# Residual spill issued by ScalarE instead of the sync queue, and the last output tile in three pieces

## The chip, the cores and the metric

The kernel runs on the eight cores of one Trainium2 chip. Every core runs the same program on its own share of the batch, and the cores do not talk to each other. The metric is the device time of one execution in microseconds, which the slowest core sets. A core has five engines that run their own instruction streams and meet at semaphores: TensorE (PE), VectorE (DVE), ScalarE (ACT), GpSimd (POOL) and SyncE (SP), whose stream here only issues transfers; it is called the sync queue below.

## The reference

One step of a one-layer decoder. A core handles one prompt sequence of 2048 tokens and 16 sample sequences of 8 tokens, 2176 tokens in all, with model width 1024.

```python
def layer(x, ...):
    h = rmsnorm(x, norm1_g)
    z = jnp.einsum('bsd,de->bse', h, w_in)                # 1024 -> 512 zx, 512 zg, 512 zp
    xc, new_lru_buf = causal_dwconv(zx, ...)              # 4 taps
    hl, h_last = rg_lru(xc, ...)                          # gates, then a linear recurrence in time
    lru_out = hl * jax.nn.gelu(zg)
    pool_out, new_pool_buf = pool_mixer(zp, ...)          # causal means over 2, 4, 8, 16 tokens
    x = x + jnp.einsum('bse,ed->bsd', concat([lru_out, pool_out]), w_out)
    h2 = rmsnorm(x, norm2_g)
    u = jnp.einsum('bsd,df->bsf', h2, ffn_up)             # 1024 -> 6144
    uc, new_ffn_buf = causal_dwconv(u, ...)               # 3 taps
    x = x + jnp.einsum('bsf,fd->bsd', jax.nn.gelu(gate) * val, ffn_down)   # 3072 -> 1024
    return x, ...
y = rmsnorm(layer(x), final_g)
```

`rmsnorm` is `x * rsqrt(mean(x * x) + EPS) * g` over the 1024 columns of a token.

## The kernel before

The program is written out by hand: each engine has a block whose loops give the order of its instructions, and every wait is a semaphore that is compared with a count (`q.wait_ge`). Nothing is reordered later.

The 2176 tokens are 17 tiles of 128 tokens (`NTILES`, index `j`); tile 3 holds the sample tokens. Work goes in three stages.

**Mixing.** Tokens go in five segments (`NSEG`, index `k`, `SEG_P` columns). A segment's tokens are normalised (`n1_sq` on ScalarE squares and sums, `rstd1` on GpSimd takes the reciprocal root in two small instructions, `n1_xn` on VectorE scales) and transposed into `H`; then TensorE runs `w_in`, ScalarE and VectorE the convolution (`conv_id`, `taps`), the gates and the recurrence, GpSimd the `forcing` terms, and TensorE `w_out` for the segment before it (`O_OF[k - 1]`, three or four tiles). For each of these tiles stand, one behind the other:

- VectorE `x1_add(j)`: x1 = x + w_out, written over the x tile in buffer `xb[j % 3]`;
- the sync queue `spill_x1(j)`: x1 to the scratch tensor `x1_d` ("x1s") in HBM, whence the last stage reads it again;
- ScalarE `n2_sq(j)`: squares of x1 with their sum; GpSimd `rstd2(j)`; VectorE `n2_xn(j)`; the sync queue `turn_n2(j)`, a transposing transfer into `H`;
- the sync queue `load_xb(j + 3)`: the x tile after next into the same buffer, which waits until the spill has landed (`out_x`) and `n2_xn(j)` is done.

The sync queue works these off in the order spill, transpose, load, tile by tile, among the loads and transposes of the coming segments. The last tile of a group is normalised in the next segment (`left_of`), except in the last: the spill of such a tile is issued in its own segment, its `n2_sq` stands behind the next segment's `conv_id`.

**Up.** 24 pairs of channel blocks by three ranges of tokens (`up_mm`, `up_id`, `up_taps`, `up_first`, `up_gelu`, `gate_mult`). The first four of these steps are interleaved with `w_out` of the last three tiles, 14 to 16.

**Down.** For each tile, 48 matmuls of 512 columns (24 per half of the 1024 outputs) into two PSUM banks, VectorE adds x1, ScalarE squares, GpSimd takes the reciprocal root (`rstd`), VectorE scales by it and by the gain `gfr`, and the sync queue stores y.

In the profile ScalarE's activations all carry line L998 (the helper `act`); `n2_sq` is told by its tile of 1024 columns, `sb_arena`. L484 is the spill, L489 `turn_n2`, L494 `turn_n1`, L474 and L480 the loads of x, L1256 `x1_add`, L1265 `n2_xn`, L1282 `taps`, L1407 the taps of up, L806 w_in, L915 and L909 up, L977 down, L1463 and L1466 the last add and scaling, L599 and L601 `rstd`, L571 the store.

Of the kernel before, what the change touches and what calls it, by code (L numbers as in the profile page):

```python
# [9 lines left out]
AF = mybir.ActivationFunctionType  # L10
ALU = mybir.AluOpType
# [7 lines left out]
EPS = 1e-6  # L19
# [48 lines left out]
def tile_row(j):  # L68

    return 128 * j if j < S_TILE else (SEQ if j == S_TILE else 128 * (j - 1))  # L70
# [19 lines left out]
class Eng:  # L90
# [22 lines left out]
    "a_uid", "a_ge", "a_ysq",  # L113

    "v_zero", "v_der", "v_n1xn", "v_zxs", "v_tap", "v_stap", "v_xcb", "v_f1", "v_f", "v_fs", "v_scan", "v_mix",
    "v_oh", "v_x1", "v_n2xn", "v_ut", "v_yadd", "v_yst",

    "p_set", "p_half", "p_n1r", "p_n2r", "p_yr", "p_gap", "p_pw", "p_a2", "p_f", "p_olc", "p_hc", "p_gm",
)
# [2 lines left out]
def build_program():  # L122
# [188 lines left out]
    number_up(1, 0)  # L311
    for pr, si in UP_ORDER[4:]:
        number_up(pr, si)
    for j in range(NTILES):
        use_two(("down", j), "v_yadd", j + 1)

    es = ExitStack()
    with es:
# [102 lines left out]
        wdc = H[:, :, 0:512]  # L421
        wdd = H[:, 0:WD_D, C_REST:C_REST + D]
        gfr = xa[:, 2, :]

        cd = Carver(0, NACC * 2 * LMAX + 128)
        xr = [cd.f32(D) for _ in range(3)]
# [39 lines left out]
        with nc.Block() as block:  # L466
            @block.sync
            def _(e):
# [7 lines left out]
                def load_xb(j):  # L476
# [1 line left out]
                        q.wait_ge(s["out_x%d" % (j % 3)], 16 * (j // 3))  # L478
                        q.wait_ge(s["v_n2xn"], j - 2)
                    e.dma_start(out=xb[j % 3], in_=x_rows(j)).then_inc(s["in_xb%d" % (j % 3)], 16)  # L480

                def spill_x1(j):
                    q.wait_ge(s["v_x1"], j + 1)
                    e.dma_start(out=x1_d[128 * j:128 * j + 128, :], in_=xb[j % 3]).then_inc(s["out_x%d" % (j % 3)], 16)  # L484

                def turn_n2(j):

# [26 lines left out]
                for k in range(NSEG + 1):  # L514
                    n1 = N1_OF[k + 1] if 0 < k < NSEG - 1 else ()
                    ahead = N1_OF[k + 2] if k + 2 < NSEG else ()
                    o = O_OF[k - 1] if k > 0 else ()
                    left = left_of(k)[1:] if 2 <= k < NSEG else ()
                    for j in n1[:2]:
                        turn_n1(j)  # L520
                    for j in ahead[:2]:
                        load_xa(j)
                    for j in left:
                        turn_n2(j)
                        load_xb(j + 3)
                    for j in n1[2:]:
                        turn_n1(j)
                    for j in ahead[2:]:
                        load_xa(j)
                    if k == NSEG - 1:  # L530

                        q.wait_ge(s["v_n1xn"], NTILES)
                        for r in range(2):
                            q.wait_ge(s["h1T%d" % r], h1_landed(NTILES - 1)[r])
                        e.dma_start(out=hc.rearrange("p a b c -> p (a b c)"), in_=stffn_d[:, :]).then_inc(s["in_stffn"], 16)
                    for j in o:
                        spill_x1(j)
                        if j == o[-1] and k < NSEG - 1:
                            continue
                        turn_n2(j)  # L540
                        if j + 3 < NTILES:
                            load_xb(j + 3)
# [22 lines left out]

                for j in range(3):
                    load_x1(j)
                for j in range(NTILES):
                    r = tile_row(j)
                    q.wait_ge(s["v_yst"], j + 1)  # L570
                    e.dma_start(out=y_d[r:r + 128, :], in_=yb[j % 2]).then_inc(s["out_y%d" % (j % 2)], 16)  # L571
                    if j + 3 < NTILES:
                        load_x1(j + 3)
                q.wait_ge(s["out_y0"], 16 * 9)
                q.wait_ge(s["out_y1"], 16 * 8)
                q.wait_ge(s["out_state"], 96)
                q.wait_ge(s["out_ffn"], 16)
# [2 lines left out]
            def _(e):  # L580
# [135 lines left out]
                for u in range(2, 3 * NPAIR):  # L716
# [25 lines left out]
                        for i in range(WD_C):  # L742
                            e.dma_start(out=wdc[:, 2 * i:2 * i + 2, :], in_=down_v[:, WD_A + WD_B + i, :].rearrange("p (h n) -> p h n", h=2)).then_inc(s["in_wdc%d" % (i // 2)], 16)
                    gate_mult(pr, si)
                for j in range(NTILES):
                    q.wait_ge(s["a_ysq"], j + 1)
                    rstd(2, j, "p_yr")

            @block.tensor
            def _(e):  # L750
# [218 lines left out]
                for pr, si in UP_ORDER[4:]:  # L969
                    up_mm(pr, si)  # L970

                def down_mm(bk, j, chunks):
                    for half in range(2):
                        for c in chunks:
                            if c >= WD_A + WD_B:
                                q.wait_ge(s["in_wdc%d" % ((c - WD_A - WD_B) // 2)], 32 if c < 24 - WD_D else 16)
                            ins = e.matmul(bk[:, half * 512:half * 512 + 512], lhsT=actT[:, c, j * 128:(j + 1) * 128],  # L977
                                           rhs=wd_of(c, half), start=(c == 0), stop=(c == 23))
                    return ins
# [5 lines left out]
                    down_mm(two(("down", j)), j, range(WD_A + WD_B))  # L985
                for j in range(4):
                    down_mm(two_of(("down", j)), j, range(WD_A + WD_B, 24)).then_inc(s["pe_down"], 1)
                for j in range(4, NTILES):
                    bk = two(("down", j))
                    q.wait_ge(s["p_gm"], up_no(NPAIR - 1, 1 if 128 * (j + 1) <= UP_C[2] else 2) + 1)  # L990
                    down_mm(bk, j, range(24)).then_inc(s["pe_down"], 1)

            @block.scalar
            def _(e):
                q = Eng(e)

                def act(out, in_, func, **kw):
                    return e.activation(out=out, in_=in_, func=func, **kw)  # L998
# [19 lines left out]

                def n2_sq(j):
                    q.wait_ge(s["v_x1"], j + 1)  # L1020
                    q.wait_ge(s["a_n1sq"], n1_done[0])
                    q.wait_ge(s["a_n2sq"], j)
                    n2_done[0] = j + 1
                    act(squares_out, xb[j % 3], AF.Square, scale=1.0 / 32.0, accum_out=stat(1, j, 0)).then_inc(s["a_n2sq"], 1)
# [194 lines left out]
                    up_id(pr, si, 1)  # L1219
                    before = (pr, si)  # L1220
                up_gelu(*before)
                for j in range(NTILES):
                    q.wait_ge(s["v_yadd"], j + 1)
                    if j == 1:

                        q.wait_ge(s["out_ffn"], 16)
                    if j >= 2:
                        q.wait_ge(s["out_y%d" % (j % 2)], 16 * (j // 2))
                    act(yb[j % 2], xr[j % 3], AF.Square, scale=1.0 / 32.0, accum_out=stat(2, j, 0)).then_inc(s["a_ysq"], 1)

            @block.vector
            def _(e):
# [227 lines left out]
                for j in range(NTILES):  # L1460
# [5 lines left out]
                    e.scalar_tensor_tensor(out=yb[j % 2], in0=xr[j % 3], scalar=stat(2, j, 2), in1=gfr, op0=ALU.mult,  # L1466
                                           op1=ALU.mult).then_inc(s["v_yst"], 1)
    return nc


# [106 lines left out]
```

## Time and profile before

| | us |
|---|---|
| runs of the kernel | 764.60, 863.71, 767.94 |
| median | 767.94 |
| the profiled execution | 766.71 |
| its span on the slowest core (core 3) | 765.1 |
| spans of the other cores | 757.2 to 763.8 |
| TensorE busy on core 3 | 709.0 (93%) |
| VectorE busy | 489.9 (64%) |
| ScalarE busy | 377.4 (49%) |
| GpSimd busy | 253.6 (33%) |

The profile is of one execution, on its slowest core; times in it count from the start of that core's span. The span is a little shorter than the time of the execution. The busy share is a mean over the three stages, which end at about 254 us (mixing, with the first up steps), 581 us (up) and 765 us (down).

### The profile page before, as it was taken

How to read it: one execution, taken by the hardware profiler on the slowest of the kernel's cores; microseconds unless marked ns; L12 is line 12 of the kernel's file. 1: busy time of each engine (PE TensorE's matmuls, PEld its weight loads, DVE VectorE, ACT ScalarE, POOL GpSimd, SP SyncE). 2: the span in 40 equal slices, each digit the busy share in tenths (PEclk: the TensorE clock that was granted, in tenths of full speed). 3: DMA queues.
4: the chain of work that ended last, by engine and by line, in shares of the span. 5: the costliest groups of instructions: out<-in, count | busy, mean ns of one | idle time of the engine just before them, and what ended most of it. 6: DMA issues, size and time to landing. Idle time of an engine off the chain costs nothing.

```text
span 765.1 us, 11382 instructions; the slowest of 8 cores (757.2 to 765.1 us)
## 1 busy us (share of the span) xinstructions
PE 709.0 (93%) x3720; PEld 355.7 (46%) x3720; DVE 489.9 (64%) x717; ACT 377.4 (49%) x617; POOL 253.6 (33%) x268
## 2 busy tenths in 40 slices
PE   1688799799889999999999999999999999999995
PEld 1234344344444455555555555555554444444442
DVE  3635969596888888878887878887884042222222
ACT  4289978687754555555555555555552011111011
POOL 6025071406074445425534434433435010000000
PEclk9999999999999999999999999999999999999999
DMA  9988196928995155415324214134028553233321
GB/s 198 145 275 166 29 237 140 247 74 168 214 256 152 49 84 84 62 21 83 47 38 56 31 27 56 14 42 56 3 54 168 123 192 111 83 111 111 110 83 55
DMA packets 77160, 81.40 MB, mean 106 GB/s; under 512 B 31247, under 2 KB 61583, under 8 KB 77086
## 3 DMA queue, kind: packets, MB, share of 16 engines
q1 hardware_dynamic: 41630, 56.13, 25.7%
q0 software_dynamic: 35472, 24.55, 23.3%
q8 instruction: 30, 0.49, 0.3%
q14 instruction: 28, 0.23, 0.1%
HBM read 79.30 MB, written 19.32 MB: 129 GB/s over the span
## 4 chain that ended last, share of the span: by engine, by line
PE 74%; DMA 6%; ACT 6%; issue 5%; DVE 5%; POOL 2%; SPq 1%; DVEq 0%; ACTq 0%; POOLq 0%
PE ps L915 35%; PE ps L977 23%; PE ps L909 10%; ACT sb_arena L998 5%; DMA sb_arena<-w_in 3%; PE ps L829 2%; PE ps L806 2%; DMA sb_H<-sb_arena 2%; DVE sb_arena L1346 1%; ACT L998 1%; DVE sb_arena L1407 1%; POOL sb_arena L662 1%; SPq L494 1%; POOL sb_stats L601 1%; DMA sb_vecs<-vecs 1%
## 5 line engine op out<-in xcount | busy, mean ns | idle before, releaser
L1407 DVE SCALAR_TENSOR_TENSOR sb_arena<-ps,sb_vecs,sb_arena 128x832 f32<-128x832 f32 (+4 forms) x384 | 284.7, 773 | 63.5 <-ACT sb_arena L998 53.3
L915 PE MATMUL ps<-sb_H,sb_xa 128*128 128x418 bf16 (+1 forms) x1536 | 274.6, 339 | 3.8 <-DMA sb_H<-sb_arena 1.9
L998 ACT ACTIVATE sb_arena<-ps,sb_vecs 128x512 f32<-128x512 f32 (+3 forms) x164 | 151.5, 925 | 161.6 <-PE ps L915 134.7
L915 PEld LDWEIGHTS ps<-sb_H,sb_xa 128*128 128x128 bf16 x1536 | 150.1, 98 | 126.5 <-issue 4.6
L998 ACT ACTIVATE sb_arena<-sb_arena 128x832 f32<-128x832 f32 (+5 forms) x118 | 98.8, 847 | 182.7 <-DVE sb_arena L1463 157.2
L644 POOL TENSOR_TENSOR sb_arena<-sb_arena 128x832 bf16<-128x832 f32 (+1 forms) x72 | 125.4, 1741 | 191.6 <-ACT sb_arena L998 156.9
L599 POOL TENSOR_SCALAR sb_stats<-sb_stats 128x1 f32<-128x1 f32 x51 | 15.3, 300 | 283.3 <-ACT sb_arena L998 282.2
L909 PE MATMUL ps<-sb_H,sb_xa 128*128 128x512 bf16 x384 | 86.6, 379 | 0.0
L1463 DVE TENSOR_TENSOR sb_arena<-ps,sb_arena 128x1024 f32<-128x1024 f32 x17 | 20.8, 1223 | 92.9 <-PE ps L977 92.9
L977 PE MATMUL ps<-sb_arena 128*128 128x512 bf16 x340 | 78.9, 379 | 0.0
L977 PE MATMUL ps<-sb_H,sb_arena 128*128 128x512 bf16 x340 | 77.8, 379 | 0.0
L806 PE MATMUL ps<-sb_H,sb_arena 128*128 128x451 bf16 (+4 forms) x320 | 66.8, 367 | 8.0 <-DMA sb_H<-sb_arena 4.9
L998 ACT ACTIVATE sb_arena<-ps 128x32 f32<-128x32 f32 (+7 forms) x160 | 51.4, 341 | 21.8 <-PE ps L829 15.8
L909 PEld LDWEIGHTS ps<-sb_H,sb_xa 128*128 128x128 bf16 x384 | 37.6, 98 | 43.6
L977 PEld LDWEIGHTS ps<-sb_H,sb_arena 128*128 128x128 bf16 x340 | 33.3, 98 | 40.1
L977 PEld LDWEIGHTS ps<-sb_arena 128*128 128x128 bf16 x340 | 33.3, 98 | 40.0
L806 PEld LDWEIGHTS ps<-sb_H,sb_arena 128*128 128x128 bf16 x320 | 32.4, 102 | 39.3 <-issue 13.6
L1466 DVE SCALAR_TENSOR_TENSOR sb_arena<-sb_arena,sb_stats,sb_xa 128x1024 f32<-128x1024 f32 x17 | 21.8, 1284 | 42.4 <-POOL sb_stats L601 42.4
L829 PE MATMUL ps<-sb_arena,sb_H 128*128 128x512 bf16 x136 | 34.2, 405 | 5.4 <-DMA sb_arena<-w_in 5.4
L601 POOL TENSOR_TENSOR sb_stats<-sb_stats,sb_mhalf 128x1 f32<-128x1 f32 x51 | 32.7, 642 | 7.6
L977 PE MATMUL ps<-sb_xa,sb_arena 128*128 128x512 bf16 x136 | 34.9, 379 | 0.0
L1282 DVE SCALAR_TENSOR_TENSOR sb_arena<-ps,sb_vecs,sb_arena 128x448 f32<-128x448 f32 (+1 forms) x48 | 27.7, 643 | 10.1 <-ACT sb_arena L998 10.1
(82 smaller groups left out, 509.8 us busy)
## 6 DMA issues: line engine op xcount, KB each, us to landing
sb_xa<-ffn_up POOLq DMA_DIRECT2D x24, 512.0 KB, 7.5
x1s<-sb_arena SPq DMA_DIRECT2D x17, 512.0 KB, 5.5
sb_arena<-x1s SPq DMA_DIRECT2D x17, 512.0 KB, 4.2
y<-sb_arena SPq DMA_DIRECT2D x17, 512.0 KB, 2.9
sb_xa<-xp SPq DMA_DIRECT2D x16, 512.0 KB, 6.2
sb_arena<-xp SPq DMA_DIRECT2D x16, 512.0 KB, 5.2
sb_arena<-ffn_down POOLq DMA_DIRECT2D x5, 512.0 KB, 9.7
sb_arena<-w_in POOLq DMA_DIRECT2D x2, 1024.0 KB, 28.0
```

The costliest lines, as they stand in the source:

```text
L601: e.tensor_tensor(out=stat(kind, j, 2), in0=stat(kind, j, 1), in1=mhalf[:, :], op=ALU.pow).then_inc(s[name], 1)
L644: e.tensor_tensor(out=actT[:, pr, c0:c0 + L], in0=acc_u[u % NACC][:, 0, 0:L], in1=acc_u[u % NACC][:, 1, 0:L], op=ALU.mult).then_inc(s["p_g ...
L806: ins = e.matmul(bk[:, 0:L + h], lhsT=w_in_bf[:, kc, m * 128:(m + 1) * 128], rhs=H[:, kc, col - h:col + L], start=(kc == 0), stop=(kc == 7))
L829: ins = e.matmul(bk, lhsT=H[:, kc, col:col + 128], rhs=w_in_bf[:, kc, 1024:1536], start=(kc == 0), stop=(kc == 7))
L909: ins = e.matmul(bk, lhsT=wt[:, kc, :], rhs=H[:, kc, 0:512], start=(kc == 0), stop=(kc == 7))
L915: ins = e.matmul(bk[:, SLOT_AT + n0 * i:SLOT_AT + n0 * i + UP_N[i]], lhsT=wt[:, kc, :], rhs=H[:, kc, c0 + n0 * i:c0 + n0 * i + UP_N[i]], s ...
L977: ins = e.matmul(bk[:, half * 512:half * 512 + 512], lhsT=actT[:, c, j * 128:(j + 1) * 128], rhs=wd_of(c, half), start=(c == 0), stop=(c = ...
L998: return e.activation(out=out, in_=in_, func=func, **kw)
L1282: e.scalar_tensor_tensor(out=o_, in0=i_, scalar=vcol(V_CW, j * 4 + c), in1=o_, op0=ALU.mult, op1=ALU.add).then_inc(s["v_tap"], 1)
L1407: e.scalar_tensor_tensor(out=o_, in0=i_, scalar=vcol(V_FCW, a * 48 + ch), in1=o_, op0=ALU.mult, op1=ALU.add).then_inc(s["v_ut"], 1)
L1463: e.tensor_tensor(out=xr[j % 3], in0=two_of(("down", j))[:, :], in1=xr[j % 3], op=ALU.add).then_inc(s["v_yadd"], 1)
L1466: e.scalar_tensor_tensor(out=yb[j % 2], in0=xr[j % 3], scalar=stat(2, j, 2), in1=gfr, op0=ALU.mult, op1=ALU.mult).then_inc(s["v_yst"], 1)
```

## The change

Two parts. In the first, the sync queue no longer issues the spill; ScalarE issues it in `n2_sq(j)`, behind its wait for `x1_add(j)` and ahead of the square. All that stands around the spill in the sync queue closes up. In the second, the last tile of the down stage is worked in three pieces of columns, 512, 256 and 256 (`Y_PIECES`), each with its matmuls, its own add, square and gain multiplication; GpSimd adds the three partial sums, and the scaling by the reciprocal root and the store are made in two halves. The third piece has PSUM banks of its own (`Y_BANKS`).

On ScalarE, at the first up steps, this stands in a row before: the first and the second `ACTIVATE` with `sb_stats` are the squares of tiles 14 and 15, the third that of tile 16; the others are `up_id` (832 or 512 columns from `ps`), its copies of 32, and gelu (from `sb_arena`).

```order
L998 ACTIVATE sb_arena<-ps,sb_vecs 128x832
L998 ACTIVATE sb_arena,sb_stats<-sb_arena 128x1024
L998 ACTIVATE sb_arena<-sb_arena 128x832
L998 ACTIVATE sb_arena,sb_stats<-sb_arena 128x1024
L998 ACTIVATE sb_arena<-ps,sb_vecs 128x512
L998 ACTIVATE sb_arena<-ps 128x32
L998 ACTIVATE sb_arena<-ps,sb_vecs 128x512
L998 ACTIVATE sb_arena<-ps 128x32
L998 ACTIVATE sb_arena,sb_stats<-sb_arena 128x1024
```

And now, from the same `up_id` on; the line of `act` is L1030, that of the spill L1053:

```order
L1030 ACTIVATE sb_arena<-ps,sb_vecs 128x832
L1053 DMA x1s<-sb_arena 128x1024
L1030 ACTIVATE sb_arena,sb_stats<-sb_arena 128x1024
L1030 ACTIVATE sb_arena<-sb_arena 128x832
L1053 DMA x1s<-sb_arena 128x1024
L1030 ACTIVATE sb_arena,sb_stats<-sb_arena 128x1024
L1030 ACTIVATE sb_arena<-ps,sb_vecs 128x512
L1030 ACTIVATE sb_arena<-ps 128x32
L1030 ACTIVATE sb_arena<-ps,sb_vecs 128x512
L1030 ACTIVATE sb_arena<-ps 128x32
L1053 DMA x1s<-sb_arena 128x1024
L1030 ACTIVATE sb_arena,sb_stats<-sb_arena 128x1024
```

A transfer to `x1s` stands ahead of each of the three squares; the order of the activations is as it was.

On the sync queue, around the load of the FFN state (`stffn`) in segment 4, before (L480 loads x, L484 spills, L489 transposes):

```order
L484 DMA x1s<-sb_arena 128x1024
L489 DMA_TRANSPOSE sb_H<-sb_arena 128x8x128
L480 DMA sb_arena<-xp 128x1024
L535 DMA sb_arena<-stffn 128x1536
L484 DMA x1s<-sb_arena 128x1024
L489 DMA_TRANSPOSE sb_H<-sb_arena 128x8x128
L480 DMA sb_arena<-xp 128x1024
```

And now (L492 loads x, L497 transposes):

```order
L497 DMA_TRANSPOSE sb_H<-sb_arena 128x8x128
L492 DMA sb_arena<-xp 128x1024
L543 DMA sb_arena<-stffn 128x1536
L497 DMA_TRANSPOSE sb_H<-sb_arena 128x8x128
L492 DMA sb_arena<-xp 128x1024
L497 DMA_TRANSPOSE sb_H<-sb_arena 128x8x128
```

The spills are gone; what was around them keeps its order.

The diff, without the numbering of one more pair of banks, the new semaphore's name, the store's final count, and the loops over the tiles of down, which now end one tile earlier:

```diff
+Y_PIECES = ((0, 512), (512, 768), (768, 1024))
+Y_BANKS = ((0, 0), (0, 512), (1, 0))
...
-                def spill_x1(j):
-                    q.wait_ge(s["v_x1"], j + 1)
-                    e.dma_start(out=x1_d[128 * j:128 * j + 128, :], in_=xb[j % 3]).then_inc(s["out_x%d" % (j % 3)], 16)
...
                     for j in o:
-                        spill_x1(j)
                         if j == o[-1] and k < NSEG - 1:
                             continue
                         turn_n2(j)
...
+                j = NTILES - 1
+                r = tile_row(j)
+                for i in range(2):
+                    cols = slice(512 * i, 512 * i + 512)
+                    q.wait_ge(s["v_yst"], j + 1 + i)
+                    e.dma_start(out=y_d[r:r + 128, cols], in_=yb[j % 2][:, cols]).then_inc(s["out_y%d" % (j % 2)], 16)
...
+                j, done = NTILES - 1, 2 * NTILES - 2
+                q.wait_ge(s["a_ysq"], j + 1)
+                e.tensor_scalar(out=y_sum(0), in0=y_part(0), scalar1=EPS, scalar2=None, op0=ALU.add).then_inc(s["p_yr"], 1)
+                for i in (1, 2):
+                    q.wait_ge(s["a_ysq"], j + 1 + i)
+                    q.wait_ge(s["p_yr"], done + i)
+                    e.tensor_tensor(out=y_sum(i), in0=y_sum(i - 1), in1=y_part(i), op=ALU.add).then_inc(s["p_yr"], 1)
+                q.wait_ge(s["p_yr"], done + 3)
+                e.tensor_tensor(out=stat(2, j, 2), in0=y_sum(2), in1=mhalf[:, :], op=ALU.pow).then_inc(s["p_yr"], 1)
...
+                def down_last(j):
+                    bks = (two(("down", j)), two(("down", j + 1)))
+                    for (a, b), (n, at) in zip(Y_PIECES, Y_BANKS):
+                        half, off = a // 512, a % 512
+                        for c in range(24):
+                            ins = e.matmul(bks[n][:, at:at + b - a], lhsT=actT[:, c, j * 128:(j + 1) * 128], rhs=wd_of(c, half)[:, off:off + b - a],
+                                           start=(c == 0), stop=(c == 23))
+                        ins.then_inc(s["pe_down"], 1)
...
                 def n2_sq(j):
                     q.wait_ge(s["v_x1"], j + 1)
+                    e.dma_start(out=x1_d[128 * j:128 * j + 128, :], in_=xb[j % 3]).then_inc(s["out_x%d" % (j % 3)], 16)
                     q.wait_ge(s["a_n1sq"], n1_done[0])
...
+                for i, (a, b) in enumerate(Y_PIECES):
+                    q.wait_ge(s["v_yadd"], j + 1 + i)
+                    act(y_squares_out[:, a:b], xr[j % 3][:, a:b], AF.Square, scale=1.0 / 32.0, accum_out=y_part(i)).then_inc(s["a_ysq"], 1)
...
+                for i, (a, b) in enumerate(Y_PIECES):
+                    n, at = Y_BANKS[i]
+                    q.wait_ge(s["pe_down"], j + 1 + i)
+                    x = xr[j % 3][:, a:b]
+                    e.tensor_tensor(out=x, in0=two_of(("down", j + n))[:, at:at + b - a], in1=x, op=ALU.add).then_inc(s["v_yadd"], 1)
+                    q.wait_ge(s["v_yadd"], j + 1 + i)
+                    e.tensor_tensor(out=yb[j % 2][:, a:b], in0=x, in1=gfr[:, a:b], op=ALU.mult).then_inc(s["v_yg"], 1)
+                q.wait_ge(s["p_yr"], 2 * NTILES + 2)
+                for i in range(2):
+                    cols = slice(512 * i, 512 * i + 512)
+                    q.wait_ge(s["v_yg"], (1, 3)[i])
+                    e.tensor_scalar(out=yb[j % 2][:, cols], in0=yb[j % 2][:, cols], scalar1=stat(2, j, 2), scalar2=None,
+                                    op0=ALU.mult).then_inc(s["v_yst"], 1)
```

## Rows read from the trace of the kernel before

**Rows 1.** The page's first line: span of the slowest core
```profile
span 765.1 us, 11382 instructions; the slowest of 8 cores (757.2 to 765.1 us)
```

**Rows 2.** Chain of work that ended last: start us, length us, what
```profile
206.12 7.90 DMA sb_H<-sb_arena
580.73 176.13 PE ps L977 x816
```

**Rows 3.** The same chain at the end of the kernel
```profile
756.96 1.23 DVE sb_arena L1463
758.33 1.06 ACT sb_arena L998
759.63 0.23 POOL sb_stats L599
759.97 0.61 POOLq L466
760.67 1.28 DVE sb_arena L1466
```

**Rows 4.** Last store of y on the sync queue: issue start, and landing
```profile
L571 SPq DMA_DIRECT2D y<-sb_arena x1: 333/333/333, 762.0 to 762.0; - x1
DMA to landing us min/median/max: 2.6/2.6/2.6
```

**Rows 5.** VectorE, groups by line and shape: busy us, mean ns, idle before
```profile
L1407 DVE SCALAR_TENSOR_TENSOR sb_arena<-ps,sb_vecs,sb_arena 128x383 f32<-128x383 f32 x48 | 29.4, 612 | 5.3 <-ACT sb_arena L998 5.2
L1305 DVE CAST sb_arena<-sb_arena 128x512 bf16<-128x512 f32 x4 | 1.7, 427 | 0.4
```

**Rows 6.** ScalarE, groups by line and shape
```profile
L998 ACT ACTIVATE sb_arena<-sb_arena 128x320 f32<-128x320 f32 x4 | 1.5, 454 | 0.0
```

**Rows 7.** TensorE timeline: w_in matmuls of segment 4 (start us, length us)
```profile
182.13 4.59 PE L806 MATMUL ps<-sb_H,sb_arena 128*128 128x323 bf16 x32
```

**Rows 8.** Spill of x1 by the sync queue: ns min/median/max
```profile
L484 SPq DMA_DIRECT2D x1s<-sb_arena x17: 326/392/1235, 99.3 to 246.0; - x17
```

**Rows 9.** ScalarE timeline, squares of tiles 0, 4, 14, 16, idle before in brackets
```profile
98.07 1.06 ACT L998 ACTIVATE sb_arena<-sb_arena 128x1024 bf16<-128x1024 f32 x1 [1.60 <-DVE sb_arena L1256]
138.12 1.06 ACT L998 ACTIVATE sb_arena<-sb_arena 128x1024 bf16<-128x1024 f32 x1 [2.38 <-DVE sb_arena L1256]
235.01 1.06 ACT L998 ACTIVATE sb_arena<-sb_arena 128x1024 bf16<-128x1024 f32 x1 [6.49 <-DVE sb_arena L1256]
243.61 1.06 ACT L998 ACTIVATE sb_arena<-sb_arena 128x1024 bf16<-128x1024 f32 x1 [4.12 <-DVE sb_arena L1256]
```

**Rows 10.** VectorE timeline: waits for GpSimd and ScalarE
```profile
109.51 1.29 DVE L1265 SCALAR_TENSOR_TENSOR sb_arena<-sb_arena,sb_stats 128x1024 bf16<-128x1024 f32 x1 [0.59 <-POOL sb_stats L601]
...
246.13 2.37 DVE L1407 SCALAR_TENSOR_TENSOR sb_arena<-ps,sb_vecs,sb_arena 128x383 f32<-128x383 f32 x6 [1.48 <-ACT sb_arena L998]
```

**Rows 11.** TensorE timeline, waits before segment 3, up, and up's later tiles
```profile
144.02 7.97 PE L806 MATMUL ps<-sb_H,sb_arena 128*128 128x451 bf16 x32 [4.86 <-DMA sb_H<-sb_arena]
214.58 11.44 PE L915 MATMUL ps<-sb_H,sb_xa 128*128 128x418 bf16 x64 [1.92 <-DMA sb_H<-sb_arena]
254.25 8.09 PE L915 MATMUL ps<-sb_H,sb_xa 128*128 128x418 bf16 x45 [1.87 <-DVE sb_arena L1427]
```

**Rows 12.** Sync queue timeline: issues near tiles 0, 4 and 10
```profile
96.86 1.23 SPq L494 DMA_TRANSPOSE sb_H<-sb_arena  x1
98.14 1.10 SPq L474 DMA_DIRECT2D sb_xa<-xp  x2
...
136.21 5.51 SPq L494 DMA_TRANSPOSE sb_H<-sb_arena  x2
200.34 0.57 SPq L484 DMA_DIRECT2D x1s<-sb_arena  x1
```

**Rows 13.** Waits by engine and line: us in total, times, longest
```profile
DVE sb_arena L1256 <- DMA sb_arena<-xp: 1.8, 2, 1.4
...
SPq L99 <- DMA x1s<-sb_arena: 27.1, 11, 4.0
```

More of the change, by code:

```diff
@@ L115 @@
     "v_zero", "v_der", "v_n1xn", "v_zxs", "v_tap", "v_stap", "v_xcb", "v_f1", "v_f", "v_fs", "v_scan", "v_mix",
-    "v_oh", "v_x1", "v_n2xn", "v_ut", "v_yadd", "v_yst",
+    "v_oh", "v_x1", "v_n2xn", "v_ut", "v_yadd", "v_yg", "v_yst",
     "p_set", "p_half", "p_n1r", "p_n2r", "p_yr", "p_gap", "p_pw", "p_a2", "p_f", "p_olc", "p_hc", "p_gm",
@@ L313, in build_program @@
         number_up(pr, si)
-    for j in range(NTILES):
+    for j in range(NTILES + 1):
         use_two(("down", j), "v_yadd", j + 1)
@@ L423, in build_program @@
         gfr = xa[:, 2, :]
+        y_squares_out = xa[:, 3, :]
         cd = Carver(0, NACC * 2 * LMAX + 128)
@@ L437, in stat, with y_part, y_sum @@
             return stats[:, n:n + 1]
+        def y_part(i):
+            return stats[:, 160 + i:161 + i]
+        def y_sum(i):
+            return stats[:, 164 + i:165 + i]
         def bank_of(key):
@@ L567, in _ @@
                     load_x1(j)
-                for j in range(NTILES):
+                for j in range(NTILES - 1):
                     r = tile_row(j)
@@ L573, in _ @@
                         load_x1(j + 3)
-                q.wait_ge(s["out_y0"], 16 * 9)
+                j = NTILES - 1
[4 more added lines that the diff above has]
+                    e.dma_start(out=y_d[r:r + 128, cols], in_=yb[j % 2][:, cols]).then_inc(s["out_y%d" % (j % 2)], 16)
+                q.wait_ge(s["out_y0"], 16 * 10)
                 q.wait_ge(s["out_y1"], 16 * 8)
@@ L744, in _ @@
                     gate_mult(pr, si)
-                for j in range(NTILES):
+                for j in range(NTILES - 1):
                     q.wait_ge(s["a_ysq"], j + 1)
                     rstd(2, j, "p_yr")
+                j, done = NTILES - 1, 2 * NTILES - 2
[7 more added lines that the diff above has]
+                e.tensor_tensor(out=stat(2, j, 2), in0=y_sum(2), in1=mhalf[:, :], op=ALU.pow).then_inc(s["p_yr"], 1)
             @block.tensor
@@ L987, in _ @@
                     down_mm(two_of(("down", j)), j, range(WD_A + WD_B, 24)).then_inc(s["pe_down"], 1)
-                for j in range(4, NTILES):
+                for j in range(4, NTILES - 1):
                     bk = two(("down", j))
@@ L991, in _ @@
                     down_mm(bk, j, range(24)).then_inc(s["pe_down"], 1)
+                down_last(NTILES - 1)
             @block.scalar
@@ L1221, in _ @@
                 up_gelu(*before)
-                for j in range(NTILES):
+                for j in range(NTILES - 1):
                     q.wait_ge(s["v_yadd"], j + 1)
@@ L1229, in _ @@
                     act(yb[j % 2], xr[j % 3], AF.Square, scale=1.0 / 32.0, accum_out=stat(2, j, 0)).then_inc(s["a_ysq"], 1)
+                j = NTILES - 1
+                for i, (a, b) in enumerate(Y_PIECES):
+                    q.wait_ge(s["v_yadd"], j + 1 + i)
+                    act(y_squares_out[:, a:b], xr[j % 3][:, a:b], AF.Square, scale=1.0 / 32.0, accum_out=y_part(i)).then_inc(s["a_ysq"], 1)
             @block.vector
@@ L1459, in _ @@
                         up_taps(pr, si)
-                for j in range(NTILES):
+                for j in range(NTILES - 1):
                     q.wait_ge(s["in_r%d" % (j % 3)], 16 * (j // 3 + 1))
@@ L1467, in _ @@
                                            op1=ALU.mult).then_inc(s["v_yst"], 1)
+                j = NTILES - 1
+                q.wait_ge(s["in_r%d" % (j % 3)], 16 * (j // 3 + 1))
+                q.wait_ge(s["out_y%d" % (j % 2)], 16 * (j // 2))
+                for i, (a, b) in enumerate(Y_PIECES):
[11 more added lines that the diff above has]
+                                    op0=ALU.mult).then_inc(s["v_yst"], 1)
     return nc
```

## The prediction

> **What bounds the kernel now.** I read the page first, then the chain of work that ended last in order of time, then the timelines of ScalarE, VectorE, TensorE and the sync queue between 95 and 262 us, then the end. The profiled execution took 766.71 us, of which its slowest core, core 3, spans 765.1 [rows 1], so 1.6 us lie around the span. It stands 1.2 us under the median of 767.94 and 2.1 above the lowest run. I sum against 766.71. On this kernel, 2% (15 us) is about what a measurement can tell from no change.
>
> The chain has three parts. From 254.25 us [rows 11] TensorE works with hardly a break: the 816 matmuls of the down stage alone are 176.13 us in one piece [rows 2]. Nothing that the change does in that stretch can count except a cost of TensorE's own. Behind the last matmul stands a serial tail of one tile: add, square, two small GpSimd steps, scaling, store [rows 3, 4]. Ahead of 254.25 the engines hand work to each other, and a delay on the chain there is carried to the end undiminished, since TensorE has no idle time later to absorb it.
>
> **The tail.** From the start of the last add to the issue of the last store is now 762.0 - 756.96 = 5.04 us, all serial [rows 3, 4]. With the change only the last 256 columns run that way; the other 768 are added, squared and multiplied by the gain while TensorE is still at its own last pieces (about 5 us of matmuls, against 1.23 for an add and 1.06 for a square of a full tile [rows 3]). Step by step, with the handovers as they stand in [rows 3]:
> - add of 256 columns out of PSUM: a 383-column form takes 0.61 [rows 5]; in proportion 0.41, so between 0.41 and 0.61; I take 0.48, as a form has some fixed part. Handover 0.14.
> - square of 256: a 320-column form takes 0.45 [rows 6], taken 0.40. Until GpSimd starts, 0.25.
> - GpSimd: the last small addition takes between 0.34, from start to start of the present first step, and 0.72, the 0.61 of the power with a handover [rows 3]; I take 0.34, as the present first step is an addition too. Power 0.61, handover 0.09.
> - scaling of two halves of 512: one tensor input each. The cast of 512 columns takes 0.43 [rows 5]; half of the present scaling, which reads two tensors, is 0.64 [rows 3]. I take 0.43 for the one input, so 0.86. Issue 0.05.
>
> Sum 3.22 us, so 1.82 saved; with each term at its upper end 4.20, so 0.84. The gain multiplication of the last piece (at most 0.61 [rows 5]) is hidden by the square and GpSimd, 1.6 us together; without that cover it would cost its length. The last store moves half the bytes: 2.6 us to landing now [rows 4], bounds 1.3 and 2.6, taken 2.2, so 0.4 saved. Against it TensorE runs 48 matmuls of 256 columns where 24 of 512 stood. One of 512 is 176.13/816 = 0.216 us [rows 2], in proportion 0.108; 32 of 323 columns took 4.59, 0.143 each [rows 7]. So the 48 cost between 5.18 and 6.88 us against 5.18; I take 0.2 more, near the lower end, since a shorter form should not cost what 323 columns do. **Tail: -1.8 - 0.4 + 0.2 = -2.0 us**, range -3.2 to +0.9.
>
> **The spill on ScalarE.** Seventeen issues leave the sync queue and stand in ScalarE's order, each behind the wait for the x1 add and ahead of the square. ScalarE never issues a transfer in this trace. The nearest price is the same transfer issued by the sync queue: 0.33 to 1.24 us, median 0.39 [rows 8]. Below that stands zero: where x1 is ready while ScalarE still computes, the issue may pass under that work. I take 0.39. Queued behind it are the square and all of ScalarE's later work; who waits is GpSimd (the reciprocal root), then VectorE (the normalisation), then the transposes. What of this lies on the path:
> - Tile 0, 98.07 us: ScalarE stood idle for 1.60 until the add [rows 9], so the issue is exposed. It delays the table load and the roots, hence GpSimd's forcing terms, behind which stand the reciprocal roots for which VectorE waits 0.59 at 109.51 [rows 10]. VectorE then starts the taps that lead to the next transposes. Full price.
> - Tiles 14 and 16, 235.01 and 243.61: idle 6.49 and 4.12 before, again released by the add [rows 9]. Both delay ScalarE's copies for VectorE, which waits 1.48 for them at 246.13 [rows 10], and TensorE waits 1.87 for VectorE at 254.25 [rows 11]. Full price each.
> - Tiles 7, 11 and 15: the add is done while ScalarE still works on what stands ahead of the square. Taken at zero; 0.39 each if an issue cannot overlap an activation.
> - The other eleven are followed by a wait of ScalarE for TensorE, or of GpSimd's small steps for its long ones, and cost nothing as long as that wait is longer than 0.4; without it they cost their 0.39.
>
> So 3 x 0.39 = 1.2, with 0 and 6 x 0.39 = 2.3 as ends, or 3 x 1.24 = 3.7 at the dearest issue. One thing more: tile 4's spill, which the sync queue issues behind the transposes of the next segment, moves to the square at 138.12 [rows 9], into the 5.51 us in which those two transposes are issued [rows 12], and TensorE waits 4.86 for them [rows 11]. Price between 0 and one issue of 0.39; taken 0.3, nearer to the issue, as the two meet in time. **Mixing: +1.5 us.**
>
> On the other side, the sync queue no longer holds spill, wait for landing and next load in one row. It waited 27.1 us for spills to land, but VectorE's x1 adds waited only 1.8 us for x loads [rows 13]: the queue gains mostly time in which nobody waits for it. TensorE's wait of 1.92 at 214.58 [rows 11] is for a transpose that landed 7.90 us after its issue at 206.12 [rows 2], with the spill issued at 200.34 ahead of it in the queue [rows 12]; with the spill gone from there it should land sooner. I count nothing, because VectorE is late next: the x1 adds of tiles 14 to 16 and the taps stand in VectorE's order, and TensorE waits for VectorE at 254.25 in any case.
>
> The Trainium skill speaks to this: the page DMA: Bandwidth & Descriptors, section Issuing engines are not separate DMA queues, says that transfers started from several engines run on the same DMA engines and that only issue time is saved. By that rule the bytes compete as before and the sum below stays at -0.5; by the row of 7.90 us alone it would be -2.4.
>
> **Sum:** 766.71 - 2.0 + 1.5 = **766.2 us**.
>
> **Rivals.**
>
> A. ScalarE's issue waits while the sync queue issues. For it: a transpose's issue is 1.23 us alone but 2.75 each when two follow one another [rows 12], so issues can hold each other up; around tile 0's square at 98.07 the sync queue issues a transpose and then two loads, until 99.24, and around tile 4's at 138.12 two transposes, until 141.72 [rows 9, 12]. Against it: at tiles 14 and 16 the queue has nothing to issue. Price: 99.24 - 98.07 = 1.2 at tile 0, and 141.72 - 138.12 = 3.6 at tile 4, of which I take half, 1.8, as TensorE's own wait for the transposes runs beside it. Time 766.2 + 3.0 = **769.2**, slower than before; it is slower from the point where these waits exceed the 0.5 that is gained otherwise. The Trainium skill has this as a rule: Perfetto Trace Analysis, section DMA Instruction — HWDGE (DVE, Sync), says that the descriptor generator is shared and is locked for one issue at a time, and that the profiled length of an issue includes the wait for the lock. No row here shows a second engine issuing through it; by that rule this rival is what happens.
>
> B. The issue costs ScalarE nothing that counts: it runs beside other work, or is far cheaper than from the sync queue. Then mixing is 0 and the time 766.71 - 2.0 = **764.7**. For it: the row of 0.33 to 1.24 is another engine's. Against it: at three tiles ScalarE has no work under which to hide it.
>
> C. The freed queue pays: transposes and loads land sooner, and TensorE's wait of 1.92 goes [rows 11]. Time 766.2 - 1.9 = **764.3**. Against it: VectorE is late next.
>
> D. The pieces do not shorten the tail: matmuls of 256 columns at 0.143 and the upper ends of the small terms give -0.84 + 1.7 = +0.9 in place of -2.0, so 766.71 + 0.9 + 1.5 = **769.1**.
>
> **How the numbers follow.** Forecast 45%, A 20%, B 17%, C 13%, D 5%. The likeliest single time is 766.2. The lowest run and the median of before are 3.3 us apart, so 1.7 either side is allowed when the ends are set: 763.0 (B or C, and a low run) to 770.0 (A or D, and a little more). All cases lie within 15 us of 767.94; only a stall of several microseconds at each of the 17 issues, or a speed-up of a stretch in which TensorE has no gaps, would leave that: faster 1%, within 2% 96%, slower 3%.
>
> **What would show it.** The sync queue has no spill; ScalarE has 17 issues, median near 0.39, those of tiles 0 and 4 longer if A holds. The stretch from TensorE's first w_in matmul to the start of the solid stretch should be 1 to 2 us longer; shorter would be C. From the last add's start to the last issue should be 3.2 us instead of 5.0, the last landing near 2.2, and the 256-column matmuls spaced by 0.11. I am wrong if ScalarE's issues take far longer than 0.5 us, if the solid stretch starts earlier by more than a microsecond, or if the tail keeps more than 4.2 us.

## The result, and the profile after

The changed kernel took 775.69 us (median of four runs, 771.23 to 778.11) against 767.22 of the kernel before in the same session: ratio 1.0117, 95% interval 1.0078 to 1.0157. It is some 9 us slower, where 766.2 was forecast and 770.0 was the end of the range. That is less than the 2% (15 us) of the prediction's bound, but well outside no change. Ratios here and below are of fast runs: a few executions, the 863.71 of the kernel before among them, fell into a second, slower state and are left out of them.

The profiled execution took 778.11 us, the longest of the four. Page, first line (answers to [rows 1]):

```profile
span 776.6 us, 11441 instructions; the slowest of 8 cores (763.7 to 776.6 us)
```

**Where the time is.** The chain of waits of the kernel after (start, length, what; answers to [rows 2]); L1008 is down, L999 the last tile's pieces:

```profile
136.99 10.82 DMA sb_H<-sb_arena
211.17 14.95 DMA sb_H<-sb_arena
593.44 165.76 PE ps L1008 x768
759.20 10.43 PE ps L999 x72
```

TensorE's timeline (answers to [rows 11]; the bracket is the idle time ahead and what ended it):

```profile
148.06 8.84 PE L828 MATMUL ps<-sb_H,sb_arena 128*128 128x451 bf16 x32 [12.29 <-DMA sb_H<-sb_arena]
226.68 13.94 PE L937 MATMUL ps<-sb_H,sb_xa 128*128 128x418 bf16 x64 [8.40 <-DMA sb_H<-sb_arena]
```

The last matmul ends at 769.63, where it ended at 580.73 + 176.13 = 756.86 [rows 2]: 12.8 us later. The two waits for transposes grew by 12.29 - 4.86 = 7.4 and 8.40 - 1.92 = 6.5, and the matmuls behind them are slower, 8.84 in place of 7.97 and 13.94 in place of 11.44: 3.4 more. Of these 17.3 us, 1.9 come back as the wait for VectorE at 254.25 [rows 11] is gone, and 2.8 as TensorE waits less for loads of w_in on this core (2.6 us in place of 5.4). That leaves 12.6; smaller differences, some 1.7 us one way ahead of segment 2 and 1.8 the other way behind it, cancel. The two profiles are of different cores, 0 and 3, so the size holds for this pair alone; over all eight cores the median wait ahead of segment 3 went from 4.6 to 8.9, and from 6.4 to 12.3 us they differ much.

The slower matmuls go with the granted clock, as the stretches show (start:end and length in us; busy time of PE, PEld, DVE, ACT, POOL; then granted clock, DMA share, GB/s). After:

```profile
133.00:148.00 15.00, 2.77 (x13) 1.08 (x11) 6.99 (x6) 8.12 (x13) 9.04 (x13) 0.72 1.15 239
148.00:157.00 9.00, 8.94 (x34) 4.02 (x35) 2.02 (x3) 2.17 (x3) 0.00 (x0) 0.71 0.47 132
```

and before:

```profile
130.00:144.00 14.00, 9.16 (x43) 3.96 (x42) 11.15 (x12) 11.55 (x18) 3.38 (x5) 1.00 1.15 233
144.00:153.00 9.00, 8.98 (x38) 4.20 (x39) 3.27 (x5) 5.33 (x9) 5.67 (x9) 0.81 0.92 203
```

TensorE, busy for 2.8 of 15 us, was granted 0.72 in the wait and 0.71 in the matmuls behind it, means between its two levels of 1.2 and 2.4 GHz; before, busy for 9.2 of 14 us, it had the upper level and 0.81 behind it. The same 32 matmuls of segment 2, with no wait ahead of them, took 6.30 in both profiles. The DMA engines moved bytes at the same rate as before, 239 and 233 GB/s; what changed, as the experiments show, is which bytes go beside the transposes.

**Why the transposes are late.** On the sync queue before, the pair ahead of segment 3 is issued from 136.21 to 141.72 [rows 12]. Behind it stands the spill of tile 4:

```profile
141.81 0.52 SPq L484 DMA_DIRECT2D x1s<-sb_arena  x1
```

After, the sync queue's pair:

```profile
133.57 6.92 SPq L502 DMA_TRANSPOSE sb_H<-sb_arena  x2
140.60 3.38 SPq L497 DMA_TRANSPOSE sb_H<-sb_arena  x1
```

and ScalarE's spills of tiles 4 and 5:

```profile
135.15 0.33 ACTq L1053 DMA_DIRECT2D x1s<-sb_arena  x1
135.57 1.06 ACT L1030 ACTIVATE sb_arena<-sb_arena 128x1024 bf16<-128x1024 f32 x1 [3.11 <-DVE sb_arena L1293]
...
138.04 0.67 ACT L1030 ACTIVATE sb_arena<-sb_arena,sb_quarter 128x448 f32<-128x448 f32 x1
138.09 0.33 ACTq L1053 DMA_DIRECT2D x1s<-sb_arena  x1
```

Before, the spill was issued only when both transposes had been. After, two spills of 512 KB start while the pair is being issued. From issue to landing the pair took, before:

```profile
L494 SPq DMA_TRANSPOSE sb_H<-sb_arena x2: 2659/2704/2750, 136.2 to 139.1; - x2
...
DMA to landing us min/median/max: 4.7/5.7/6.7
```

and after:

```profile
L502 SPq DMA_TRANSPOSE sb_H<-sb_arena x2: 3288/3396/3503, 133.6 to 137.0; - x2
...
DMA to landing us min/median/max: 10.8/11.3/11.7
```

Over the eight cores the slower of the two landed 5.3 to 6.7 us after its issue before, and 8.0 to 12.2 after (medians 6.3 and 9.8). Tile 10's transpose ahead of up went the same way, from 7.90 [rows 2] to 14.95, with the spills of tiles 11 and 12 issued at 212.79 and 216.27; its medians over the cores are 8.0 and 10.4.

**ScalarE's issues** (answers to [rows 8]) were short:

```profile
L1053 ACTq DMA_DIRECT2D x1s<-sb_arena x17: 326/327/354, 93.1 to 255.9; - x17
```

The issue at 138.09 runs under an activation that began at 138.04.

**The waits of [rows 13]** after:

```profile
DVE sb_arena L1293 <- DMA sb_arena<-xp: 10.3, 3, 6.0
...
SPq L102 <- DMA x1s<-sb_arena: 5.2, 4, 2.6
```

The sync queue was freed as meant, 27.1 us of waiting down to 5.2 (medians of the cores 27.4 and 4.8). VectorE still waited longer for loads of x, 10.3 us and not 1.8 (medians 5.2 and 1.9).

**The tail** (answers to [rows 3, 4]):

```profile
769.72 0.42 DVE L1512 TENSOR_TENSOR sb_arena<-ps,sb_arena 128x256 f32<-128x256 f32 x1 [1.67 <-PE ps L999]
770.24 0.42 ACT L1030 ACTIVATE sb_xa<-sb_arena 128x256 f32<-128x256 f32 x1 [2.11 <-DVE sb_arena L1512]
...
770.96 0.19 POOL L767 TENSOR_TENSOR sb_stats<-sb_stats 128x1 f32<-128x1 f32 x1 [2.42 <-ACT sb_xa L1030]
771.29 0.57 POOL L769 TENSOR_TENSOR sb_stats<-sb_stats,sb_mhalf 128x1 f32<-128x1 f32 x1
772.03 0.88 DVE L1519 TENSOR_SCALAR sb_arena<-sb_arena,sb_stats 128x512 f32<-128x512 f32 x2 [1.35 <-POOL sb_stats L769]
```

The two stores, by their issues (the second lands last, 3.1 us after its issue):

```profile
L586 SPq DMA_DIRECT2D y<-sb_arena x2: 332/358/384, 772.6 to 773.0; - x2
...
DMA to landing us min/median/max: 2.0/2.6/3.1
```

From the last add to the last issue it is 773.0 - 769.72 = 3.3 us (5.04 before); to the last landing 6.4 (7.64 before).

### The profile page after: what moved, and what is told of

Same layout as the page of the kernel before. It is cut to its first block, busy times and chain, and to the rows that moved or that the text cites. A ratio compares the mean times of both kernels' runs of the same rounds, so it can differ in the third digit from the quotient of the medians.

```text
span 776.6 us, 11441 instructions; the slowest of 8 cores (763.7 to 776.6 us)
## 1 busy us (share of the span) xinstructions
PE 712.5 (92%) x3744; PEld 359.3 (46%) x3744; DVE 490.6 (63%) x723; ACT 378.1 (49%) x621; POOL 252.9 (33%) x270
## 4 chain that ended last, share of the span: by engine, by line
PE 80%; DMA 9%; DVE 4%; issue 3%; ACT 2%; SPq 1%; DVEq 0%; POOL 0%; POOLq 0%; ACTq 0%
PE ps L937 35%; PE ps L1008 21%; PE ps L931 11%; PE ps L828 4%; DMA sb_H<-sb_arena 3%; DMA sb_arena<-w_in 3%; PE ps L911 2%; PE ps L916 2%; DMA sb_xa<-xp 2%; PE ps L851 2%; ACT sb_arena L1030 2%; PE ps L999 1%; DVE sb_arena L1383 1%; DVE sb_arena L1354 1%; PE ps L839 1%
## 5 line engine op out<-in xcount | busy, mean ns | idle before, releaser
L1030 ACT ACTIVATE sb_arena<-ps,sb_vecs 128x512 f32<-128x512 f32 (+3 forms) x164 | 151.4, 925 | 174.4 <-PE ps L937 138.9
L1030 ACT ACTIVATE sb_arena<-sb_arena 128x832 f32<-128x832 f32 (+5 forms) x117 | 97.9, 845 | 181.7 <-DVE sb_arena L1500 148.0
L828 PE MATMUL ps<-sb_H,sb_arena 128*128 128x451 bf16 (+4 forms) x320 | 68.3, 373 | 17.1 <-DMA sb_H<-sb_arena 12.3
L1500 DVE TENSOR_TENSOR sb_arena<-ps,sb_arena 128x1024 f32<-128x1024 f32 x16 | 19.6, 1223 | 87.3 <-PE ps L1008 87.3
L1008 PE MATMUL ps<-sb_arena 128*128 128x512 bf16 x320 | 74.3, 379 | 0.0
L1008 PE MATMUL ps<-sb_H,sb_arena 128*128 128x512 bf16 x320 | 73.2, 379 | 0.0
L1030 ACT ACTIVATE sb_arena<-ps 128x32 f32<-128x32 f32 (+7 forms) x160 | 51.6, 342 | 12.3 <-PE ps L851 7.5
L828 PEld LDWEIGHTS ps<-sb_H,sb_arena 128*128 128x128 bf16 x320 | 32.7, 104 | 49.8 <-issue 25.2
L1008 PEld LDWEIGHTS ps<-sb_H,sb_arena 128*128 128x128 bf16 x320 | 31.3, 98 | 37.8
L1008 PEld LDWEIGHTS ps<-sb_arena 128*128 128x128 bf16 x320 | 31.3, 98 | 37.7
L1293 DVE TENSOR_TENSOR sb_arena<-ps,sb_arena 128x1024 f32<-128x1024 f32 x17 | 20.7, 1221 | 22.4 <-DMA sb_arena<-xp 10.3
L911 PE MATMUL ps<-sb_arena 128*128 128x512 bf16 x136 | 32.1, 379 | 1.6 <-ACT sb_arena L1030 1.6
## 6 DMA issues: line engine op xcount, KB each, us to landing
sb_arena<-ffn_down POOLq DMA_DIRECT2D x5, 512.0 KB, 11.4
```

Source lines behind the costliest of these rows:

```text
L828: ins = e.matmul(bk[:, 0:L + h], lhsT=w_in_bf[:, kc, m * 128:(m + 1) * 128], rhs=H[:, kc, col - h:col + L], start=(kc == 0), stop=(kc == 7))
L911: e.matmul(bk[:, r], lhsT=mixP[:, kc - 4, col:col + 128], rhs=w_out_bf[:, kc, r], start=(kc == 4), stop=False)
L1293: e.tensor_tensor(out=xb[j % 3], in0=two_of(("wout", j))[:, :], in1=xb[j % 3], op=ALU.add).then_inc(s["v_x1"], 1)
```

## Experiments

**Theory 1:** on a queue of its own the spill is no longer ordered behind the transposes that TensorE waits for; its bytes share the DMA engines with them, and they land late. **Rival:** seventeen issues in ScalarE's order, each in front of a square, add up.

"Wait 3" and "wait up" below are TensorE's waits for a transpose ahead of segment 3 and of up, medians of the eight cores in the profiled execution (a core without one counts 0). "Over the pieces" is the difference of two ratios to the kernel before, times 768, its interval from both. By it the changed kernel stands 10.4 us over the pieces. The diffs are shortened. Those of "pieces alone", "four spills later" and "two tiles" are against the changed kernel, that of "written twice" against "two tiles", the others against the pieces.

| kernel | ratio to before | median us | wait 3 | wait up |
|---|---|---|---|---|
| before | 1 | 767.22 to 768.1 | 4.6 | 1.7 |
| changed kernel | 1.0117 (1.0078 to 1.0157) | 775.69 | 8.9 | 3.9 |
| pieces alone | 0.9981 (0.9969 to 0.9993) | 766.62 | 5.4 | 2.2 |
| spill alone | 1.0114 (1.0096 to 1.0132) | 777.44 | 7.7 | 4.1 |
| four spills later | 1.0033 (1.0013 to 1.0054) | 770.12 | 5.2 | 0.4 |
| 17 small transfers | 1.0011 (0.9991 to 1.0032) | 769.45 | 5.5 | 2.1 |
| two tiles by ScalarE | 1.0063 (1.0036 to 1.0090) | 773.29 | 11.5 | 1.9 |
| the two written twice | 1.0113 (1.0086 to 1.0141) | 776.72 | 14.2 | 3.4 |
| spill behind transpose | 1.0077 (1.0049 to 1.0105) | 773.04 | 5.2 | 6.6 |
| load later | 1.0003 (0.9984 to 1.0022) | 768.56 | 5.7 | 3.7 |
| three small transfers | 0.9991 (0.9971 to 1.0011) | 767.44 | 5.3 | 1.4 |

**The two parts apart.** Pieces alone:

```diff
 def n2_sq(j):
-    e.dma_start(out=x1_d[...], in_=xb[j % 3])
...
 for j in o:
+    spill_x1(j)
```

> The last tile in pieces, as changed; the spill issued by the sync queue as before. Theory 1 (the spill on ScalarE's own queue runs beside transposes for which TensorE waits, and makes them late): TensorE's wait for transposes ahead of segment 3 is back at 3 to 5 us and the time is that of before less the tail's saving, 767.2 - 2.3 = 764.9 us. Rival (the pieces of the last tile or their extra waits cost time): 768 or more.

Spill alone is the reverse: the last tile as in the kernel before, the spill on ScalarE.

> The spill issued by ScalarE, as changed; the last tile in one, as before. Theory 1: all of the loss is here, 775.7 + 2.3 = 778.0 us, with TensorE's wait for transposes ahead of segment 3 at 6 to 12 us on every core. Rival (the pieces cost part of the loss): under 775.

The pieces save 1.5 us (0.5 to 2.4), less than the 2.3 of the expectation, and no version of this study is faster; the spill alone costs 8.8 (7.4 to 10.1). All of the loss is in the move of the spill. With the spill alone the wait ahead of segment 3 was 4.7 to 12.6 us on the eight cores, on two of them below the 6 that was expected.

**Four spills later**, all seventeen on ScalarE:

```diff
 def n2_sq(j):
-    e.dma_start(out=x1_d[...], in_=xb[j % 3])
+    if j not in (4, 5, 11, 12): spill(j)
...
     conv_id(k, c)
+    if k == 3 and c < 2: spill((4, 5)[c])
...
 up_id(0, 1, 0)
+spill(11)
 up_id(0, 1, 1)
+spill(12)
```

> As changed, all 17 spills still issued by ScalarE on its own queue, but those of tiles 4 and 5 behind the first two copies of segment 3 (which wait for TensorE's matmuls behind the transposes), those of tiles 11 and 12 behind the first copies of up. Theory 1: TensorE's wait ahead of segment 3 falls from 6 to 12 us to 3 to 5, and the time to 765 to 768 us. Rival (it is ScalarE's issues, or a second queue as such, that cost): the time stays at 773 to 777, since as many issues stand on ScalarE.

With four of the seventeen issued at another time, 6.5 of the 10.4 us are gone and both waits are back. Tile 10's transpose landed after 6.8 us (median), against 8.7 with the pieces and 10.4 in the changed kernel. But 4.0 us (2.2 to 5.8) remain over the pieces, more than theory 1 alone had. On the slowest core of this run TensorE waited for VectorE and not for a transpose where up's later tiles begin:

```profile
259.31 16.02 PE L938 MATMUL ps<-sb_H,sb_xa 128*128 128x418 bf16 x90 [2.97 <-DVE sb_arena L1473]
```

Seven of the eight cores have this wait, 2.1 to 3.0 us; with the pieces four have it, 1.4 to 2.3. Together with the wait for a transpose ahead of up it makes 3.0 us in both kernels (medians of the sums): what is saved ahead of up is waited for VectorE.

**The issues without the bytes:** the pieces with the spill on the sync queue, and 17 issues of 64 KB on ScalarE.

```diff
 def n2_sq(j):
+    e.dma_start(out=tiny_d[...], in_=vecs[:, 0:128])
```

> The tail in pieces, the spill issued by the sync queue as before, and ScalarE issues a small transfer (64 KB of a table into a scratch tensor that nobody reads) at each of the 17 places where the changed kernel has its spill. Theory 1: nothing but the exposed issues is added, 0.33 us at three places: 764.9 + 1.0 = 765.9 us at most. Rival (ScalarE's issues and what waits behind them cost): 773 us or more.

Over the pieces 2.3 us (0.5 to 4.1): between the two expectations. The waits for transposes are those of the pieces, so this is ScalarE's own time or 1 MB more of traffic, and about a quarter of the loss at most likely size. ScalarE's queue had as many packets here as in the changed kernel, with an eighth of the bytes. Here, and then in the changed kernel (packets, MB, share of the DMA engines):

```profile
q10 hardware_dynamic: 2448, 1.12, 0.5%
q10 hardware_dynamic: 2448, 8.91, 3.4%
```

The slower of the pair of transposes landed after 6.8 us here (median of the cores; 7.3 with the pieces). As many transfers and packets, issued beside the pair as in the changed kernel, did not delay it; their bytes did. The same at tiles 0, 14 and 16 alone (`if j in (0, 14, 16)`):

> The tail in pieces and the spill on the sync queue; ScalarE issues small transfers of 64 KB at tiles 0, 14 and 16 alone, the three at which the prediction took the issue to be exposed. If the term of the prediction is right (three exposed issues, the others free), the time is that with all seventeen small transfers, 1.2 to 2.3 us above the pieces alone: 767.8 to 769.5. If the others are what costs, it is within 0.7 us of the pieces alone: 766.0 to 767.3.

0.8 us (-1.0 to 2.6) over the pieces: it does not tell the two expectations apart. How the cost of the issues is spread over the tiles stays open.

**Two tiles alone.** ScalarE spills tiles 4 and 5, the sync queue the other fifteen:

```diff
 def n2_sq(j):
-    e.dma_start(out=x1_d[...], in_=xb[j % 3])
+    if j in (4, 5): e.dma_start(out=x1_d[...], in_=xb[j % 3])
...
 for j in o:
+    if j not in (4, 5): spill_x1(j)
```

> The tail in pieces; ScalarE issues the spills of tiles 4 and 5 alone, in front of their squares; the sync queue issues the other fifteen as before. Theory 1 (these two spills run beside the two transposes that TensorE waits for ahead of segment 3, where they stood behind them in one queue): most of the loss returns from two of seventeen issues. TensorE's wait ahead of segment 3, median of the eight cores, 8 to 9 us instead of 5.4 with the pieces alone; time 4 to 6 us above the pieces alone, 770.5 to 773. Rival (the loss is the sum of seventeen issues on ScalarE): two issues of 0.33 cost at most 0.7, so at most 767.5, and the wait stays near 5.4.

Two issues of 0.33 cost 6.3 us (4.0 to 8.6) over the pieces, a little above the 4 to 6 expected, and the wait of 11.5 is above the 8 to 9 expected. The rival falls as the main cause. On the slowest core the pair of transposes took

```profile
L507 SPq DMA_TRANSPOSE sb_H<-sb_arena x2: 3217/3338/3460, 130.7 to 134.0; - x2
...
  PE ps L835: 12.9, 1
...
DMA to landing us min/median/max: 10.4/10.9/11.4
```

**The dose.** Each of the two written a second time, to a scratch tensor (the loads of tiles 7 and 8 into these buffers wait for it too):

```diff
     if j in (4, 5):
         e.dma_start(out=x1_d[...], in_=xb[j % 3])
+        e.dma_start(out=twin_d[...], in_=xb[j % 3])
```

> As the kernel in which ScalarE spills tiles 4 and 5 alone, but ScalarE writes each of the two tiles twice, the second time to a scratch tensor that nobody reads, so 2 MB instead of 1 MB run beside the two transposes. Theory 1 with sharing by bytes: a spill of 512 KB alone lands 2.6 us after its issue in the trace of the changed kernel, so 1 MB more takes up to 5.2 us of the same DMA engines; TensorE's wait ahead of segment 3 grows by 2 to 5 us over that kernel, the time by about as much, 773 to 777. Rival (the transposes only lose their place once, whatever follows, or the clock alone is what costs): the wait and the time stay within 1 us of that kernel.

The median wait rose from 11.5 to 14.2, the time by 3.8 us (0.9 to 6.8); the pair of transposes now took

```profile
L510 SPq DMA_TRANSPOSE sb_H<-sb_arena x2: 3970/6234/8499, 133.4 to 137.5; - x2
...
  PE ps L838: 14.4, 1
...
DMA to landing us min/median/max: 13.1/14.7/16.4
```

On the profiled core of each kernel the later landing goes from 6.7 (before) or 8.5 us (pieces alone) with no spill beside the pair to 11.4 with 1 MB and 16.4 with 2 MB: some 3 to 5 us per MB, with the same transposes each time. Over all eight cores the medians are 7.3 with the pieces, 11.3 and 14.8 (ranges 6.4 to 8.5, 7.7 to 14.4, 9.3 to 16.4): some 4 us per MB. Part of the time can be ScalarE's, whose second issues took 0.45 to 1.80 us. The rival of this run, that the transposes lose their place only once, falls too.

**The order within the one queue.** Pieces, with each spill behind its tile's transpose:

```diff
-    spill_x1(j)
     turn_n2(j)
+    spill_x1(j)
     load_xb(j + 3)
```

> The tail in pieces; all seventeen spills on the sync queue, but each behind its own tile's transpose instead of ahead of it, wherever both stand side by side. Theory 1 (what stands ahead of or beside a transpose in the DMA engines delays it): transposes of the tiles in the output part land sooner, tile 10's chain of 7.90 us shrinks by about the 2.6 of one spill, and TensorE's wait ahead of up goes from 1.9 to near 0; time 764 to 766. First rival (VectorE is late next, as the prediction had it): 766 to 767, no difference to the pieces alone. Second rival (loads of x behind the later spills come late and VectorE's adds wait for them): over 768.

7.4 us (5.0 to 9.7) over the pieces: the opposite of what theory 1 gave for this order. The second rival holds: VectorE waited 9.7 us for loads of x, with the pieces 2.8 (medians). The next transposes came late too, and TensorE's wait ahead of up is 6.6. The chain shows why: the queue waits for the spill's landing before the load (L492), and the next transpose (L501) stands behind that.

```profile
186.11 6.77 DMA x1s<-sb_arena
192.95 0.33 SPq L492
193.37 6.48 SPq L501
199.94 11.72 DMA x1s<-sb_arena
211.72 0.33 SPq L492
```

The sync queue waited 53 us for spills on this core, against 27.1 [rows 13]. The order spill, transpose, load lets the spill land while VectorE normalises.

**The load later**, so that this wait goes without a second queue: spill of tile j, load for tile j + 2, transpose of tile j.

```diff
     spill_x1(j)
+    if j > o[0]: load_xb(j + 2)
     turn_n2(j)
-    load_xb(j + 3)
```

> The tail in pieces; all seventeen spills on the sync queue ahead of their tile's transpose as before; but the next load into a spilled buffer, for which the sync queue waits until the spill has landed, stands behind the next tile's spill instead of ahead of it. Theory, from the run with each spill behind its transpose (there the sync queue waits 6.8 and 11.8 us for a spill to land, and the next transpose stands behind that wait): what the order of the one queue costs is this wait, so with the wait moved back the spill of the next tile starts earlier, is out of the transpose's way, and TensorE's wait ahead of up falls from 2.7 (pieces alone, median of the cores) to under 2; time 763 to 766. Rival (that wait hides under VectorE's normalisation anyway, and the load that comes later makes VectorE's x1 add wait): 767 or more.

Over the pieces 1.7 us (0 to 3.4): not faster, as the rival had it. The sync queue's wait for spills fell to between 7 and 12 us on the eight cores, from 21 to 32 with the pieces alone, and TensorE's wait ahead of up did not fall (3.7; with the pieces 2.2, or the 2.7 of the expectation over the seven cores that waited). Taking the queue's waiting away gained nothing, as in the changed kernel.

## Why the prediction was wrong

- **The step that failed** is the last of the mixing part: tile 4's spill, which moves into the 5.51 us of the two transposes' issues, with a "Price between 0 and one issue of 0.39; taken 0.3". The collision was seen and priced as an issue. What collides is the bytes: the wait ahead of segment 3 grew by 4.3 us (medians), and the two tiles alone lengthened it by 6.1 and cost 6.3 us of time, with the lower granted clock behind the wait. The upper bound should have been the transposes' landing with 1 MB beside them. Tile 5 was not counted at all.
- **"I count nothing" for the 1.92 at 214.58** missed, as the wait grew. A spill did leave the queue ahead of tile 10's transpose, but two came beside it from the other queue: 14.95 us in place of 7.90, and the median wait 3.9 in place of 1.7. The reason given, that VectorE is late next, was borne out where this wait was removed: with four late spills seven cores waited for VectorE instead.
- **The bytes "compete as before"** was the prediction's reading of the Trainium skill, DMA: Bandwidth & Descriptors, section Issuing engines are not separate DMA queues. The trace agrees with the rule itself (239 against 233 GB/s around the same wait), but not with "as before", which was mine: with one queue the spill's bytes came behind the transposes, with two they go beside them. The same page of the Trainium skill, section Queues, rings and completion order, says that a DMA engine goes round between its queues packet by packet; the landings of 6.7 or 8.5, 11.4 and 16.4 us agree with that. That the size of the packets counts is what the small transfers show.
- **ScalarE's issue** was 0.33 instead of 0.39, exposed where ScalarE stood idle (135.15) and hidden under an activation where it had work (138.09), as forecast. The sum of 1.2 (0 to 2.3) stands against 2.3 (0.5 to 4.1) with small transfers: not contradicted, not confirmed.
- **Rival A fell**, though its sign was right: no issue of ScalarE took over 0.354 (0.357 on any core), also not between 133.57 and 140.49, where the sync queue issues two transposes. The lock that the Trainium skill names (Perfetto Trace Analysis, section DMA Instruction — HWDGE (DVE, Sync)) does not show on ScalarE's side here; the sync queue's own transposes of this pair went from at most 2.75 to 3.50 each. The reading of 2.75 for each that follows another did not hold either: two other pairs of the kernel before took 2.69 (at 91.30) and 2.57 (at 168.72) for both, and a single transpose 6.13 (at 190.19). **C fell**: freeing the queue saved no time, here, with the later load or with four late spills, where the wait ahead of up did go. **B** would need mixing at zero, and the spill alone costs 8.8.
- **The tail** held in its steps: add 0.42 (0.48 forecast), square 0.42 (0.40), small addition to power 0.33 (0.34), scalings 0.88 (0.86), in all 3.3 against 3.22; the 48 short matmuls are about 0.1 us each, 10.43 for all 72. One term missed: the last half store landed after 3.1 us, not 2.2, so 0.5 was lost where 0.4 was to be saved. By the profile the tail saves 7.64 - 6.4 = 1.2 us, by the runs 1.5, of the 2.0 forecast. D fell.

Still open: what part of the loss is tiles 11 and 12 rather than 4 and 5 was not tried by itself. The two median waits grew by 3.5 and 1.7 us over the pieces, half of the 10.4; the slowest core, which sets the time, had both at their longest in the profiled execution. Why two spills alone bring a longer median wait ahead of segment 3 (11.5) than all seventeen (8.9) was not followed up. The 2 to 4 us that remain with late spills or small transfers have no settled cause.

## What to carry to other kernels

A transfer that stands in a queue behind one that the bottleneck waits for is ordered by that queue; before moving it to another engine, look at what it will then run beside, and price it by the bytes on the shared DMA engines, not by the issue. A queue that waits a lot is not thereby a bound: look at who waits for the queue. If a spill has to move, its place in time can matter more than the engine that issues it: here 6.5 of 10.4 us.

## What was not expected of the hardware

- Bulk transfers from one queue delayed two transposes from another by 3 to 5 us per MB (the dose, above), and as many transfers with as many packets and an eighth of the bytes did not.
- Behind a wait of 12.3 us of TensorE the granted clock was 0.71 over the next 9 us and 32 matmuls took 8.84 us. Behind a wait of 4.9 it was 0.81 and they took 7.97, and with no wait ahead 6.30.
- Two half stores issued 0.4 us apart landed 2.0 and 3.1 us after their issues; the one store of twice the size had taken 2.6 [rows 4].
